# Head norm of a two-layer encoder: the chunk's squares in two fp32r parts, and gate parts spread anew

## The diff under test

The squares of a chunk (in `ki`) are copied by ScalarE into an fp32r tile, VectorE takes the difference of the two into a second fp32r tile, and TensorE multiplies both by the ones and adds them in one bank. The gate parts that stand beside the chunks go from 2, 3, 3, 2, 3, 3, 2 (chunks 0 to 6) to 2, 2, 3, 3, 2, 2, 2, 2 (chunks 0 to 7); the first two parts of the output projection both stand in chunk 8, where chunks 7 and 8 had one each. VectorE's copy of the last gate moves from chunk 7 to chunk 8.

```diff
@@ -56,7 +56,7 @@
 J_ZG, J_Q, J_K = 2, (32, 34), (35, 36)
 J_W = (9, 17, 25, 33)
 J_SG = (37, 38, 40, 42)
-J_CHUNKS, J_CHUNK_SCORES = (39, 41, 43), (2, 5, 8)
+J_CHUNKS, J_CHUNK_SCORES = (39, 41, 43), (2, 5, 9)
 J_O, J_MLP = 44, 52
 NJ = J_MLP + 12 * GROUPS - GT
 SET_JOBS = ((NJ + 1) // 2, NJ // 2)
@@ -341,6 +341,8 @@
         st = at("st", [128, NC - 1, 4, DV], A_T)
         key_vals = at("key_vals", [128, 4, DV], A_T, extra=4 * (NC - 1) * 4 * DV)
         keys_t = at("keys_t", [128, 2, 4, 128], A_ACC)
+        osq_h = at("osq_h", [128, 4, C], A_ACC, f32r)
+        osq_l = at("osq_l", [128, 4, C], A_T, f32r, extra=4 * (NC - 1) * 4 * DV)
 
         h_old_full = at("h_old", [128, 3, 2, BN], A_D)
         h_old_last = [at(f"h_old{i}", [128, 2, LAST.bn], a) for i, a in enumerate((A_D, A_D + 1, A_SG))]
@@ -517,6 +519,7 @@
         vtok_ready, keys_ready, st_sum, st_ready = sem("vtok_ready"), sem("keys_ready"), sem("st_sum"), sem("st_ready")
         g_s, g_o, g_ss = sem("g_s"), sem("g_o"), sem("g_ss")
         p_fwd, p_ready = sem("p_fwd"), sem("p_ready")
+        osq_high, osq_low = sem("osq_high"), sem("osq_low")
         osq_ready, o_copied, ss_log, ors_ready, oy_ready = (sem(n) for n in ("osq_ready", "o_copied", "ss_log", "ors_ready", "oy_ready"))
         o_gated = sem("o_gated")
         sq_y, acc_done = sem("sq_y"), sem("acc_done")
@@ -1369,11 +1372,13 @@
                     ins.then_inc(g_o, 1)
 
                 def squares(c):
-                    pe.wait_ge(osq_ready, l * NC + c + 1)
+                    pe.wait_ge(osq_high, l * NC + c + 1)
                     if c >= 1:
                         pe.wait_ge(ss_log, l * NC + c)
-                    nc.tensor.matmul(banks[:, 3, 0:HEADS * C], ones[:, :], ki[:, :, chunk(c)], start=True, stop=True)\
-                        .then_inc(g_ss, 1)
+                    out = banks[:, 3, 0:HEADS * C].rearrange("p (i c) -> p i c", c=C)
+                    nc.tensor.matmul(out, ones[:, :].bitcast(f32r), osq_h[:, :, :], start=True, stop=False)
+                    pe.wait_ge(osq_low, l * NC + c + 1)
+                    nc.tensor.matmul(out, ones[:, :].bitcast(f32r), osq_l[:, :, :], start=False, stop=True).then_inc(g_ss, 1)
 
                 def gate_part(h, k):
                     if k == 0:
@@ -1392,8 +1397,8 @@
                     gate_part(1, k)
                     for work, args in hooks.get(KT + k, ()):
                         work(l, *args)
-                beside = ([(1, 6), (1, 7)], [(2, 0), (2, 1), (2, 2)], [(2, 3), (2, 4), (2, 5)], [(2, 6), (2, 7)],
-                          [(3, 0), (3, 1), (3, 2)], [(3, 3), (3, 4), (3, 5)], [(3, 6), (3, 7)])
+                beside = ([(1, 6), (1, 7)], [(2, 0), (2, 1)], [(2, 2), (2, 3), (2, 4)], [(2, 5), (2, 6), (2, 7)],
+                          [(3, 0), (3, 1)], [(3, 2), (3, 3)], [(3, 4), (3, 5)], [(3, 6), (3, 7)])
                 gate_part(1, 5)
                 for c in range(NC):
                     if c + 1 < NC:
@@ -1402,11 +1407,10 @@
                     if c < len(beside):
                         for h, k in beside[c]:
                             gate_part(h, k)
-                    elif c == 7:
+                    elif c == 8:
                         pe.wait_ge(w_ready, l * COUNTED_UNITS + U_OUT + 3)
                         take_set(l, J_O)
                         out_part(0, 0)
-                    elif c == 8:
                         out_part(0, 1)
                     else:
                         out_part(0, 2)
@@ -1794,6 +1798,12 @@
                     act.wait_ge(g_o, l * NC + c + 1)
                     nc.scalar.activation(by_rows(ki[:, :, c * C:(c + 1) * C]),
                                          banks[:, 4:6, 0:2 * C].rearrange("p r (j c) -> p r j c", j=2), ACT.Square).then_inc(osq_ready, 1)
+                    act.wait_ge(osq_ready, l * NC + c + 1)
+                    if c == 0:
+                        act.wait_ge(g_kv, (l + 1) * (NC - 1))
+                    else:
+                        act.wait_ge(g_ss, l * NC + c)
+                    nc.scalar.activation(osq_h[:, :, :], ki[:, :, c * C:(c + 1) * C], ACT.Copy).then_inc(osq_high, 1)
 
                 def head_norm(c):
                     act.wait_ge(g_ss, l * NC + c + 1)
@@ -2548,6 +2558,15 @@
                     V.tensor_copy(by_rows(qi[:, :, c * C:(c + 1) * C]),
                                   banks[:, 4:6, 0:2 * C].rearrange("p r (j c) -> p r j c", j=2)).then_inc(o_copied, 1)
 
+                def square_low(c):
+                    dve.wait_ge(osq_high, l * NC + c + 1)
+                    if c == 0:
+                        dve.wait_ge(st_ready, (l + 1) * (NC - 1))
+                    else:
+                        dve.wait_ge(g_ss, l * NC + c)
+                    V.tensor_tensor(osq_l[:, :, :], ki[:, :, c * C:(c + 1) * C], osq_h[:, :, :].bitcast(f32), ALU.subtract)\
+                        .then_inc(osq_low, 1)
+
                 def out_normed(c):
                     dve.wait_ge(ors_ready, l * NC + c + 1)
                     dve.wait_ge(o_copied, l * NC + c + 1)
@@ -2566,7 +2585,7 @@
                         .then_inc(x_lo, 1)
 
                 for c in range(NC):
-                    if c in (1, 4, 7):
+                    if c in (1, 4, 8):
                         h = c // 3 + 1
                         scaled_out(l, J_SG[h], 0, done(l, J_SG[h]), blk(sg[:, h, :]))
                     if c == 7:
@@ -2578,6 +2597,7 @@
                     if c == 8:
                         lru_lo(2)
                     out_copy(c)
+                    square_low(c)
                     if c == 7:
                         lru_lo(1)
                     if c == 8:
```

## The computation

```python
def gla_group(q, k, v, g_out, zg_f, zg_b, wg_f, bg_f, wg_b, bg_b, head_norm):
    ...
    o = gla_bidirectional(q, k.astype(jnp.float32), v.astype(jnp.float32), g_f, g_b)
    o = o.reshape(B, T, GLA_HEADS, GLA_DV)
    o = o * lax.rsqrt(jnp.mean(o * o, axis=-1, keepdims=True) + EPS)
    o = o.reshape(B, T, GLA_WIDTH).astype(in_dtype) * head_norm
    return o * jax.nn.silu(g_out)
```

## The kernel as it stood

| | before |
|---|---|
| median of 3 runs | 2213.05 us (2212.99 to 2215.45) |
| the profiled execution's own time | 2213.07 us |
| its span in the profile | 2211.3 us |
| TensorE matmul busy | 2171.4 us (98%) |
| TensorE weight load busy | 1969.0 us (89%) |
| VectorE busy | 1625.7 us (74%) |
| ScalarE busy | 972.2 us (44%) |
| GpSimd busy | 281.7 us (13%) |
| mean granted TensorE clock | 0.997 |

### One profiled run, no edit

One profiled execution on the slowest core, in us unless ns is written; L12 is line 12 of the kernel. 1 busy time (PEld: TensorE's weight loads), 2 busy tenths in 40 slices (PEclk: granted clock), 3 DMA queues, 4 the chain that ended last, 5 costly groups with the idle time before them and its releaser, 6 DMA issues.

```text
span 2211.3 us, 34689 instructions
## 1 busy us (share of the span) xinstructions
PE 2171.4 (98%) x13888; PEld 1969.0 (89%) x13888; DVE 1625.7 (74%) x1687; ACT 972.2 (44%) x1109; POOL 281.7 (13%) x173
## 2 busy tenths in 40 slices
PE   7999999999999999999999999999999999999998
PEld 6899989999999999999978999887788888888888
DVE  6788635576878877979687886354768779778897
ACT  4886423352433433333347873242524333433435
POOL 2212215112000000000311212151120000000000
PEclk9999999999999999999999999999999999999999
DMA  4011103245654654554341111022556555643744
GB/s 140 31 51 39 39 20 96 76 176 198 245 183 145 219 182 169 185 210 164 113 141 32 51 39 39 20 95 69 179 206 233 190 181 169 237 171 126 254 152 153
DMA packets 126930, 299.45 MB, mean 135 GB/s; under 512 B 9841, under 2 KB 30577, under 8 KB 126833
## 3 DMA queue, kind: packets, MB, share of 16 engines
q1 hardware_dynamic: 59568, 171.53, 22.3%
q10 hardware_dynamic: 67264, 126.55, 16.8%
HBM read 264.19 MB, written 33.85 MB: 135 GB/s over the span
## 4 chain that ended last, share of the span: by engine, by line
PE 82%; DVE 9%; ACT 6%; issue 2%; DMA 1%; POOL 0%; SPq 0%; DVEq 0%; ACTq 0%; POOLq 0%
PE banks L1223 22%; PE banks L1260 22%; PE banks L843 18%; PE banks L1013 5%; PE banks L1069 3%; PE banks L900 3%; DVE xc L2358 1%; PE banks L905 1%; ACT li L1679 1%; ACT lr L1679 1%; PE banks L1360 1%; PE banks L888 1%; PE banks L887 1%; PE banks L1367 1%; PE banks L1337 1%
## 5 line engine op out<-in xcount | busy, mean ns | idle before, releaser
L1223 PE MATMUL banks<-X,w_hl 128*128 128x260 f32 (+1 forms) x2268 | 363.3, 320 | 0.0
L1223 PEld LDWEIGHTS banks<-X,w_hl 128*128 128x128 f32 x2268 | 324.0, 188 | 33.8 <-DVE Y L2629 0.4
L1260 PE MATMUL banks<-sum_hi,w_hl 128*128 128x260 f32 (+1 forms) x1440 | 310.6, 320 | 0.0
L843 PE MATMUL banks<-X,w_hl 128*128 128x348 f32 (+2 forms) x1680 | 301.9, 335 | 0.0
L843 PEld LDWEIGHTS banks<-X,w_hl 128*128 128x128 f32 x1680 | 271.7, 188 | 14.0 <-issue 1.3
L1069 PE MATMUL banks<-X,w_hl 128*128 128x348 f32 (+2 forms) x1584 | 261.6, 325 | 9.8 <-ACT li L1679 6.9
L1069 PEld LDWEIGHTS banks<-X,w_hl 128*128 128x128 f32 x1584 | 252.7, 190 | 17.4 <-ACT li L1679 8.6
L1260 PEld LDWEIGHTS banks<-sum_hi,w_hl 128*128 128x128 f32 x1440 | 223.6, 188 | 21.1
L1260 PE MATMUL banks<-sum_lo,w_hl 128*128 128x260 f32 (+1 forms) x720 | 191.2, 320 | 0.0
L735 POOL TENSOR_SCALAR w_hl<-w_raw 128x1024 fp32r<-128x1024 f32 x37 | 43.4, 1173 | 989.8 <-PE banks L1223 515.5
L1900 ACT ACTIVATE sum_hi<-hid 128x1040 fp32r<-128x1040 f32 (+1 forms) x72 | 76.8, 1066 | 200.4 <-PE banks L1260 200.4
(11 more groups left out here) (283 smaller groups left out, 3937.8 us busy)
## 6 DMA issues: line engine op xcount, KB each, us to landing
w_raw<-w_units SPq DMA_DIRECT2D x142, 512.0 KB, 3.5
r<-w_units SPq DMA_DIRECT2D x88, 512.0 KB, 3.8
X<-t_mem ACTq DMA_DIRECT2D x52, 520.0 KB, 5.5
X<-t_mem ACTq DMA_DIRECT2D x52, 512.0 KB, 5.5
X<-t_mem SPq DMA_DIRECT2D x32, 520.0 KB, 5.5
X<-t_mem SPq DMA_DIRECT2D x32, 512.0 KB, 5.5
t_extra<-t_mem ACTq DMA_DIRECT2D x19, 520.0 KB, 4.4
t_extra<-t_mem ACTq DMA_DIRECT2D x19, 512.0 KB, 5.1
```

Source lines behind the costliest of these rows:

```text
L843: ins = nc.tensor.matmul(out[:, b, lead:t.width(b)], wp, xp[:, b * t.bn + lead:b * t.bn + t.width(b)], start=first and n == 0, stop=last a ...
L1223: ins = nc.tensor.matmul(banks[:, first + b, 0:t.block], wp, xp[:, b * t.block:(b + 1) * t.block], start=opens and (half, kk, i) == (0, 0, ...
L1260: ins = nc.tensor.matmul(out[:, m + b, :], wp, xp[:, k, b * t.block:(b + 1) * t.block], start=k == 0 and i == 0, stop=k == 1 and i == 2)
```

## Measured

Slower: a run takes 0.81% more time than it did.

The changed kernel takes 2231.06 us (median of 4 runs, 2230.16 to 2232.70); beside it the kernel before took 2213.02 us. The ratio is 1.0081, with a 95% interval of 1.0068 to 1.0093: 18 us slower. The span of the profiled execution is 2228.5 us (2230.26 us by its own time) where it was 2211.3 us, and the mean granted TensorE clock is 0.992 where it was 0.997.

What follows compares the result with a forecast made beforehand. The prediction took TensorE to bound the kernel in the head norm's loop, so waits before the squares are paid in full. Its terms, -5.4 + 13 + 2.4 = +10 us, gave 2223 us, range 2217 to 2229.

Steps and rivals of the forecast that it cites:

- The saving: Squares' products in each of 20 chunks: two fp32r products take 0.43 us instead of 0.70, saving 0.27 each, 5.4 us in all.
- The gap at chunk 7: Chunk 7, each of two layers: squares end about 6.9 us behind the last gate part instead of 0.43, adding 13 us.
- The norm product's length: VectorE's norm product in chunk 7: GpSimd holds it up to 2.77 us, as before the change.
- The last chunk: Last chunk, one part long: GpSimd's 2.60 us can hold VectorE's subtraction, adding an estimated 1.2 us a layer, 2.4 us.
- slower products after the gap: TensorE's products behind chunk 7's wait: taken as slower only for the range's upper end, 2229 us.
- The rival: Chunk 7: VectorE and ScalarE run far enough ahead to cover its chain, leaving only the saving, 2207.6 us; faster given 0.07.

## Review

### Why the prediction missed

The change makes the kernel 18 us slower, and the respread of the gate parts alone does it: with only the respread and the plain squares the kernel took 2230.85 us, with only the two-part squares 2213.43 us (median; 2209.20 to 2220.03), against 2212.77 us for the kernel before and 2231.06 us for both together. A slower kernel was forecast, at 2223 us; the time lies above the range of 2217 to 2229. What costs the time is a gap of TensorE in chunk 7, where the last gate part now ends late, and the work behind that gap, which ran at half the clock. The forecast had the gap and not the clock.

- **The saving.** 5.4 us were forecast over 20 chunks, from two fp32r products of 0.22 us in place of a plain fp32 one of 0.70 us. Each took 0.19 us, so a chunk saves 0.32 us, 6.4 us over 20. The Trainium skill, "FP8 and Floating Point Precision", section "TensorE Precision Notes", counts four passes through the array for true FP32; the trace agrees, as 0.70 us for 416 columns, at a granted clock of 1.00 (2.4 GHz), is 1.68 ns or four cycles a column.
- **The gap at chunk 7.** 13 us were forecast: the last gate part now ends in chunk 7, ScalarE's first copy into X waits for it ahead of that chunk's norm, scores and square, and VectorE's norm product is held beside GpSimd. Measured: 7.30 and 7.27 us from the gate to the end of the squares, where the two new products by themselves take 0.38 and 0.37: 13.8 us in all. The size was nearly right, but its cause was told too narrowly. The prediction blamed the chain of square, copy and subtraction. With the plain squares the gap was 5.62 us all the same, since the next scores wait for the selection that stands behind the same norm product.
- **The norm product's length** held: 2.77 us before and 2.75 us after, where it takes 0.59 us undisturbed. The Trainium skill, "GPSIMD Engine Reference", section Specifications, says that GpSimd's SBUF interfaces are shared with VectorE, with contention for VectorE instructions that have two SBUF inputs. The trace agrees: the norm product has two, and ended 0.46 us behind GpSimd's.
- **The last chunk.** 2.4 us were forecast, 1.2 a layer. Measured, beyond the chunk with its saving taken off: 0.8 and 1.8 us, 2.6 us in all. The three terms so counted are -6.4 + 13.8 + 2.6 = +10.0 us, and the forecast had -5.4 + 13 + 2.4 = +10. That the sum agrees so closely is luck: a saving set 1.0 us too small made up for a gap set 0.8 us and a last chunk set 0.2 us too small.
- **The step that failed: the work behind the gap was taken at its old length.** The range's upper end allowed for "slower products after the gap", but the sum had no term for them. In the gap the granted clock fell from 1.00 to 0.50, and chunk 8's products ran at 0.50 (for some nine microseconds in the first layer, seven in the second): scores 1.65 us instead of 0.91, output products 1.96 instead of 1.07. From the gap to the start of chunk 8's squares that cost 4.0 us in the first layer and 3.1 us in the second, 7.1 us that no term held. With the gap filled by plain fp32 products that nobody reads, the gap stayed (6.62 us from the gate to the start of the last squares' product, against 6.59), the clock stayed at 1.00, and the kernel took 2223.45 us instead of 2231.06. So the forecast's time is that of the gap without the clock, and the clock is the missing 7 to 8 us. The Trainium skill, "TensorE: Matmul & The Clock Gate", section "What's actually happening", says that a monitor halves the array's clock when it has been idle. The trace agrees: 0.50 after the gap, 1.00 where plain fp32 products filled it.
- **The rival** (ScalarE and VectorE run far enough ahead to cover chunk 7's chain) was wrong: ScalarE did not run ahead, for it stood idle 8.41 us at the copy into X, until the last gate part was done.

With that copy, high part and low part, moved behind chunk 7's square and split, the kernel took 2220.40 us. Chunk 7 then ran through, but chunk 8 stood still for 3.52 us, until 0.10 us behind the end of VectorE's copy of the last gate, which now came behind two low parts. That the output part waited for this copy's bank is read from that distance and the program; it was not tried by itself.

### What to carry to other kernels

Before work is moved between stages, list who waits for its last piece, and what stands behind that wait in the waiter's queue: here one ScalarE copy held the norm, the scores and the square behind it. When a gap on TensorE is forecast, price the work behind it at the lower clock as well; here that was 7 to 8 us beside 13 us of gap. And try the parts of a change alone: by the median the new products cost nothing by themselves, and gained nothing either.

### What the runs showed that was not expected

Products that nobody reads made the changed kernel faster by 7.6 us, by holding the granted clock at 1.00 through a gap of 6.6 us; it was still 10 us slower than the kernel before. A filling with fp32r products that left TensorE standing still for 1.21 and 0.88 us did not hold the clock (2230.72 us, 0.50 behind the gap), while in the profiled execution with the split alone a standstill of 1.43 us, behind ordinary work, left it at 1.00. So the length of a standstill alone does not tell whether the clock falls. With the split alone the time also varied more than in the kernel before, 2209.20 to 2220.03 us at mean granted clocks of 0.998 to 0.994, against 2210.79 to 2217.97 us at 0.999 to 0.996 over all runs of the latter; where in the kernel that comes from is not shown. VectorE's low parts of X beside GpSimd took 4.56 us for two where one alone takes 1.23 us.
